# One choice of the ring's half for each block, in place of one for each unit, in the branch for 129 to 160 tokens

**Profiler page.** One profiled execution on the slowest core, in us unless ns is written; L12 is line 12 of the kernel. 1 busy time (PEld: TensorE's weight loads), 2 busy tenths in 40 slices (PEclk: granted clock), 3 DMA queues, 4 the chain that ended last, 5 costly groups with the idle time before them and its releaser, 6 DMA issues.

```text
span 1547.9 us, 21755 instructions
## 1 busy us (share of the span) xinstructions
PE 1385.7 (90%) x6805; PEld 981.2 (63%) x6806; DVE 1066.2 (69%) x1003; ACT 863.0 (56%) x885; POOL 231.9 (15%) x176
## 2 busy tenths in 40 slices
PE   8987899999898688879998888889999999888886
PEld 8975778888777444546665444446788788445442
DVE  4898454545574667367775777776888888876775
ACT  5354343444532566356665666575777677666663
POOL 0790000000000210020000500501500600600000
PEclk9986799999999799989999999999999999999999
DMA  9731135555408399847776999999999899999993
GB/s 321 248 113 51 55 128 186 190 190 190 137 23 304 110 375 396 319 143 256 257 260 212 332 397 392 396 396 391 395 380 338 317 371 347 335 392 395 393 394 137
DMA packets 200607, 424.18 MB, mean 274 GB/s; under 512 B 9887, under 2 KB 46963, under 8 KB 200563
## 3 DMA queue, kind: packets, MB, share of 16 engines
q1 hardware_dynamic: 195732, 419.57, 74.7%
q10 hardware_dynamic: 4830, 4.00, 0.9%
HBM read 422.49 MB, written 1.05 MB: 274 GB/s over the span
## 4 chain that ended last, share of the span: by engine, by line
PE 66%; DVE 17%; ACT 9%; issue 4%; DMA 2%; ACTq 1%; DVEq 1%; POOL 0%; SPq 0%; POOLq 0%
PE ps L1579 15%; PE ps L1581 14%; PE ps L1580 14%; DVE w_lo L1007 6%; PE ps L2026 6%; ACT w_hi L555 5%; PE ps L2027 5%; DVE raw L1077 2%; PE ps L1984 2%; DMA raw<-in_moe_w_up 2%; PE ps L2095 2%; PE ps L2146 2%; PE ps L2132 2%; DVE w_lo L1001 1%; ACT raw L853 1%
## 5 line engine op out<-in xcount | busy, mean ns | idle before, releaser
L1007 DVE TENSOR_TENSOR w_lo<-raw,w_hi 128x2048 fp32r<-128x2048 f32 x266 | 599.9, 2286 | 149.9 <-ACT w_hi L555 149.7
L555 ACT ACTIVATE w_hi<-raw 128x2048 fp32r x266 | 505.3, 1914 | 110.7 <-PE ps L1581 33.5
L1579 PE MATMUL ps<-w_hi,ra 128*128 128x512 f32 (+2 forms) x704 | 276.3, 392 | 14.2 <-DVE w_lo L1007 8.1
L2026 PE MATMUL ps<-w_hi,ra 128*128 128x512 f32 x490 | 209.5, 427 | 84.2 <-DVE w_lo L1007 73.4
L1581 PE MATMUL ps<-w_hi,ra 128*128 128x512 f32 (+2 forms) x704 | 268.8, 382 | 0.0
L1580 PE MATMUL ps<-w_lo,ra 128*128 128x512 f32 (+2 forms) x704 | 268.6, 382 | 0.0
L2026 PEld LDWEIGHTS ps<-w_hi,ra 128*128 128x128 f32 x490 | 94.1, 192 | 179.9 <-DVE w_lo L1007 134.7
L1001 DVE TENSOR_TENSOR w_lo<-raw,w_hi 128x2048 fp32r<-128x2048 f32 x62 | 142.8, 2306 | 91.9 <-ACT w_hi L550 91.6
L2027 PE MATMUL ps<-w_lo,ra 128*64 128x512 f32 x490 | 196.0, 400 | 0.0
L1579 PEld LDWEIGHTS ps<-w_hi,ra 128*128 128x128 f32 (+1 forms) x704 | 130.7, 186 | 63.6 <-issue 19.4
L550 ACT ACTIVATE w_hi<-raw 128x2048 fp32r<-128x2048 f32 x62 | 118.6, 1916 | 67.0 <-PE ps L1581 65.4
(11 more groups left out here) (276 smaller groups left out, 1679.7 us busy)
## 6 DMA issues: line engine op xcount, KB each, us to landing
raw<-in_moe_w_up SPq DMA_DIRECT2D x112, 1024.0 KB, 9.2
raw<-in_moe_w_gate SPq DMA_DIRECT2D x112, 1024.0 KB, 9.0
raw<-in_moe_w_down SPq DMA_DIRECT2D x112, 1024.0 KB, 10.3
raw<-in_ffn_w_gate SPq DMA_DIRECT2D x22, 512.0 KB, 3.7
raw<-in_ffn_w_up SPq DMA_DIRECT2D x22, 512.0 KB, 4.7
raw<-in_ffn_w_down SPq DMA_DIRECT2D x11, 1024.0 KB, 4.8
raw<-in_nsa_conv_w_in SPq DMA_DIRECT2D x9, 1024.0 KB, 12.0
raw<-in_gmlp_w_in SPq DMA_DIRECT2D x8, 1024.0 KB, 5.0
```

Of the source, the lines that this page charges most:

```text
L555: a.activation(w_hi[:, p % PARTS, :], moe_raw(e, p, b), ACT.Copy).then_inc(hi_done, n)
L1007: v.tensor_tensor(w_lo[:, p % PARTS, :], moe_raw(e, p, b), w_hi[:, p % PARTS, :].bitcast(F32), ALU.subtract).then_inc(lo_done, n)
L1579: t_.matmul(dst, lh, rh, start=start, stop=False)
L2026: t_.matmul(dst, both, rh, start=start, stop=False)
```

**Starting point.**

- Median of 3 runs: 1548.95 us (1543.82 to 1552.66)
- The profiled execution: 1549.73 us, span 1547.9 us
- TensorE matmul busy: 1385.7 us (90%)
- VectorE, ScalarE busy: 1066.2 us (69%), 863.0 us (56%)
- Mean granted clock of TensorE: 0.966
- Matmuls of the 32-token group, into (L2095): x224, first at 646.1, last at 815.4 us
- The same, down (L2112): x112, first at 696.4, last at 836.3 us

**Reference program.**

```python
D_MODEL = 1024; SEQ = 256
N_EXPERTS = 8; TOP_K = 2; EXPERT_FF = 3584

def swiglu(x, w_gate, w_up, w_down):
    return (jax.nn.silu(x @ w_gate) * (x @ w_up)) @ w_down

def moe_swiglu(x, w_router, w_gate, w_up, w_down):
    ...
    logits = (h @ w_router).astype(jnp.float32)
    top_logit, top_e = lax.top_k(logits, TOP_K)
    top_w = jax.nn.softmax(top_logit, axis=-1)
    ...
    yb = lax.map(expert_block, (xb, block_e))   
    out = jnp.zeros((n + 1, D), jnp.float32).at[row_tok].add(yb * row_w[:, None])
```

**Change tried.**

`mixed_into` and `mixed_down` take the half as an argument and no longer branch. The head (four units), each of the loop's six blocks (six units and two waits) and the last down pair are each one body given to `by_half`, which emits it for either half. The matmuls, their operands, order and waits stay as they are. TensorE's program holds these bodies, with the matmuls of the first 128 tokens in them, twice.

```diff
--- before.py
+++ after.py
@@ -2083,41 +2083,33 @@
                 with pe.Else():
                     products(1)
 
-            def mixed_into(u, e, b, p, first=False):
+            def mixed_into(u, e, b, p, half, first=False):
 
                 for a in range(2):
                     into_unit(u, e, b, p, a, 0, first)
-
-                    def quarter(half):
-                        w = raw[:, BLOCK_UNITS * half + p + a, :]
-                        for cc in range(4):
-                            o = QUARTER * (4 * a + cc)
-                            last = t_.matmul(ps[QUARTER * cc:QUARTER * cc + QUARTER, 6 + u, :], xq[:, o:o + QUARTER],
-                                             w[:, 512 * cc:512 * cc + 512], start=a == 0, stop=a == 1)
-                        last.then_inc(unit_used, 1)
-
-                    by_half(e, b, quarter)
-
-            def mixed_down(e, b, p, stop=False):
+                    w = raw[:, BLOCK_UNITS * half + p + a, :]
+                    for cc in range(4):
+                        o = QUARTER * (4 * a + cc)
+                        last = t_.matmul(ps[QUARTER * cc:QUARTER * cc + QUARTER, 6 + u, :], xq[:, o:o + QUARTER],
+                                         w[:, 512 * cc:512 * cc + 512], start=a == 0, stop=a == 1)
+                    last.then_inc(unit_used, 1)
+
+            def mixed_down(e, b, p, half, stop=False):
 
                 for a in range(2):
                     down_unit(e, b, p, a, 1, stop)
-
-                    def quarter(half):
-                        w = raw[:, BLOCK_UNITS * half + p + a, :]
-                        for cc in range(2):
-                            o = QUARTER * (2 * a + cc)
-                            for q in range(2):
-                                at_ = QUARTER * (2 * q + cc)
-                                last = t_.matmul(ps[at_:at_ + QUARTER, 2 + q, :], htq[:, o:o + QUARTER],
-                                                 w[:, cc * D + q * 512:cc * D + q * 512 + 512], start=False, stop=False)
-                        if stop and a == 1:
-                            for q in range(2):
-                                last = t_.matmul(ps[:, 2 + q, :], zeros[:, :], w_hi[:, (p + a) % PARTS, 0:512],
-                                                 start=False, stop=True)
-                        last.then_inc(unit_used, 1)
-
-                    by_half(e, b, quarter)
+                    w = raw[:, BLOCK_UNITS * half + p + a, :]
+                    for cc in range(2):
+                        o = QUARTER * (2 * a + cc)
+                        for q in range(2):
+                            at_ = QUARTER * (2 * q + cc)
+                            last = t_.matmul(ps[at_:at_ + QUARTER, 2 + q, :], htq[:, o:o + QUARTER],
+                                             w[:, cc * D + q * 512:cc * D + q * 512 + 512], start=False, stop=False)
+                    if stop and a == 1:
+                        for q in range(2):
+                            last = t_.matmul(ps[:, 2 + q, :], zeros[:, :], w_hi[:, (p + a) % PARTS, 0:512],
+                                             start=False, stop=True)
+                    last.then_inc(unit_used, 1)
 
             def small_down(e, b, p, stop=False):
 
@@ -2209,24 +2201,31 @@
 
             def mixed(e, before, after):
 
-                mixed_into(1, e, 0, 2, True)
-                mixed_into(0, e, 0, 4)
+                def head(half):
+                    mixed_into(1, e, 0, 2, half, True)
+                    mixed_into(0, e, 0, 4, half)
+
+                by_half(e, 0, head)
                 combine(e, before, 2)
                 h_transpose(e, 0, 2)
                 pt_transpose(e, 2)
                 pe.wait_ge(acc_done, 4 * e + 4)
                 open_sums(2, 2)
                 with pe.Fori(1, MOE_BLOCKS) as b:
-                    pe.wait_ge(pt_sb, e + 1)
-                    mixed_into(1, e, b, 0)
-                    pe.wait_ge(mhl_done, MOE_BLOCKS * e + b)
-                    mixed_into(0, e, b, 2)
-                    mixed_down(e, b, 4)
+
+                    def block(half):
+                        pe.wait_ge(pt_sb, e + 1)
+                        mixed_into(1, e, b, 0, half)
+                        pe.wait_ge(mhl_done, MOE_BLOCKS * e + b)
+                        mixed_into(0, e, b, 2, half)
+                        mixed_down(e, b, 4, half)
+
+                    by_half(e, b, block)
                     h_transpose(e, b, 2)
                 with pe.If(after < NONE):
                     gather(e + 1, after, e, 2)
                 pe.wait_ge(mhl_done, MOE_BLOCKS * e + MOE_BLOCKS)
-                mixed_down(e, MOE_BLOCKS, 0, True)
+                by_half(e, MOE_BLOCKS, lambda half: mixed_down(e, MOE_BLOCKS, 0, half, True))
 
             pe.wait_ge(routed, 1)
             k0 = pe.value_load(flag[0:1, 1:2], min_val=0, max_val=NONE)
```

**Forecast.** The prediction took TensorE to set the pace where the change acts. Removed branches saving 1 to 3.4 us and cold code giving back 2 us were summed to about 1.5 us less: 1547.5 us, range 1540 to 1555.

**After the run.** Change in run time: +1.1%.

The kernel after takes 1563.71 us (1561.15 to 1564.49, 5 runs) against 1544.78 us of the kernel before in the same comparison: ratio 1.0107, 95% interval 1.0088 to 1.0127, so 13.6 to 19.6 us slower. The profiled execution spans 1561.9 us against 1547.9, which is 14.0 us more.

What follows compares the result with a forecast made beforehand.

Steps and rivals of the forecast that it cites:

- TensorE sets the pace there: In the 129-to-160-token expert, 646 to about 837 us, time saved between TensorE's instructions would reach the kernel's end.
- the stretch that the prediction looked at: Four stretches from 700 to 820 us, with TensorE busy for all of each and DMA share at 0.74 to 0.79.
- a covered branch costs next to nothing: At the 32-token group's edges, 0.32 us steps were read as matmul type change; the sequencer runs ahead, mostly covering branches.
- allowance of 1 to 3.4 us for 34 branches: Likely saving in the 129-to-160-token expert: 34 removed branches at 0.03 to 0.1 us each; ceiling 6.8 us.
- the price of the added code: In the doubled loop body, the second copy is met cold at its first use, giving back 2 us.
- the row that the price was taken from: Chain step of 1.93 us of issue from the expert's head to its loop, taken as one cold step.
- The sum itself: Whole change: branches saved against cold code added, -3.4 to +1 us, about 1.5 us less.
- The named way to the slower side: Longer jumps cost a fresh fetch in each of six blocks, 12 us, giving 1559 us; slower by over 0.5% had 0.11.

**Why the prediction was wrong.**

It forecast 1547.5 us with a range of 1540 to 1555 and gave "slower" 0.11. Measured were 1563.71 against 1544.78 us, ratio 1.0107 (1.0088 to 1.0127).

**The main cause.** Behind the expert of the changed branch, TensorE waits for its own code. The doubled bodies make that expert's code 283 instructions longer. When it is done, the sequencer, the part of TensorE that takes in its instructions, no longer holds the end and the head of the loop over the experts, and fetches them one after the other. The gap ahead of the next expert's first matmul grows from 3.52 to 17.87 us. That is 14.35 us more, and the profiled spans differ by 14.0; the timed runs put the loss at 13.6 to 19.6 us. With the old branch and 275 instructions that never run set inside it, the kernel took 1561.52 us (one run) beside 1546.73 and had a gap of 18.14 us. With the same instructions outside it, it took 1545.94 us, no change (ratio 0.9983 to 1.0014), though its gap had grown too, to 9.25 us: there the loop's end was fetched and its head was not.

**Right: TensorE sets the pace there, and time lost reaches the end.** The 14 us stay to the last step of the chain, 14.0 us later after the change. But the gap is not in the stretch that the prediction looked at.

**Right: a covered branch costs next to nothing.** The prediction read the 0.32 us steps around the 32-token matmuls as those of a change of matmul type, because one stood behind the transposes too. They are still 0.32 and 0.33 us without a branch, and five blocks of the loop take 122.54 us in both kernels. Its allowance of 1 to 3.4 us for 34 branches was still too much: from its first matmul to its last the whole expert got 0.4 us shorter.

**Wrong: the price of the added code.** This step failed. The prediction said that "the second copy is met cold at its first use", for 2 us, and looked for the cost inside the doubled body. It did not ask what that code pushes out, and who needs it next. The first use cost nothing that shows, and no code is fetched between 684.83 and 828.44 us, through nearly all of the loop of six blocks. The cost came after the last use, at the loop's end, its head and the next expert, as four waits in a row of 5.35, 7.00, 3.16 and 3.34 us in the sequencer's records, of which the first runs in part under the last matmuls.

**Wrong: the row that the price was taken from.** A step of 1.93 us of "issue" between head and loop was read as a cold piece of code. It is 1.93 us in every one of the eight kernels, wherever their fetches fall, so it is no fetch. It isn't TensorE's time at all: the step ahead of it in the chain and the one behind it (669.49 us) are VectorE's, and VectorE is busy in it with the split of a unit, while TensorE waits 10.60 us for VectorE. Timelines of VectorE and TensorE in the kernel before:

```profile
667.28 2.29 DVE L1007 TENSOR_TENSOR w_lo<-raw,w_hi 128x2048 fp32r<-128x2048 f32 x1 [1.51 <-ACT w_hi L555]
673.57 1.97 PE L2146 MATMUL ps<-ident,raw 128*128 128x128 f32 x8 [10.60 <-DVE raw L1522]
```

The row that mattered stood in the same chain: 3.52 us of issue at 837.52, with a code fetch at 837.92 us behind the branch to the next expert. That was what one real miss cost there.

**The sum itself was loose.** It ran from -3.4 to +1 us, about 1.5 us less. With 1 to 3.4 us saved and 2 us given back it comes to -1.4 to +1 us; the 2 us stand at one end of it alone. That is small beside the miss.

**The named way to the slower side had the family and not the place.** It was a fetch in each of six blocks, 12 us, 1559 us. The loop of six blocks pays for none: no block is longer than before. The size came near by luck.

**How the code comes in.** The Trainium skill, page "Runtime: NRT & Kernel Launch", section "Instruction fetch mechanics", has the code come in blocks of 16 KiB, 256 instructions, and says: "A taken branch whose target isn't in the current 2-page window forces a DMA fetch of the target page before execution can continue". The trace agrees with the block (35 fetches, 0.57 MB) and with the wait, 3.3 to 7.0 us a branch behind this expert. The same section of the Trainium skill gives TensorE room for 2048 instructions. The loop over the experts had 2823 in the compiled program before the change, and behind this expert the trace has it jump back to its head without a fetch. So the trace does not agree with an unbroken window: blocks that lie apart are kept. And which blocks stay is not a matter of the loop's length alone, as a kernel with 832 instructions less than the changed one took 1579.99 us.

**What stays open.** By which rule the sequencer drops a block. Lengthening the expert's path by 140 or 143 instructions, in either of two places, brings the full gap; 275 outside the path bring a part of it, and removing 832 elsewhere brings a second one of 17.32 us between other experts. Neither the length of the loop nor that of the path explains all of them. Whether a kernel's two groups of times 10 us apart (1561.6 and about 1572 us, with head and last pair alone changed) come from this is also open.

**What to carry to other kernels.**

In a kernel with loops and branches at run time, code can act as a working set like data: before a body is doubled to save branches, count what a pass through it reaches over, and look at the jumps behind it, the loop's end, its head and the next target. A long "issue" gap that no semaphore ends, with packets on the instruction queue beside it, was this here; it cost several microseconds a jump, where the covered branches cost next to nothing. Dead code put inside and outside the path is a cheap test for it, and shortening code elsewhere is no safe cure.

**What the runs showed of the hardware.**

- A jump that waits for its code takes 3.3 to 7.5 us in the sequencer's records of the eight kernels, though a fetch is 0.9 to 2.4 us on its queue. Quiet DMA engines do not make it free: 3.34 us at 851.42 with their share at 0.03 (850 to 860 us). The waits follow each other: in the gap of 17.87 us each fetch starts 0.5 to 2.9 us after the branch or load that waits for it.
- Code that is jumped over counts: with 275 instructions inside the path that never run, TensorE stood still for 18.14 us in place of 3.52.
- 25 branches fewer on a busy TensorE: 0.00 us over five blocks. 34 fewer over the whole expert: 0.4 us at most.
- Moving all code of the loop by 65 instructions took one wait of four away, 2.9 us. The fetches and the compiled program put a block's end between two of the loop head's first instructions, and the move took it out from there.
- After the gap TensorE's granted clock is low, 0.59 from 850 to 860 us. From the first matmul of the next expert to the step at 862.68 before it is 21.6 us, and to 876.77 after it is also 21.6 us, so this cost nothing on top.
